# Latent stage of a two-layer encoder on 8 cores: order of the input transfers, a small inverse root, order of the last chunk's squares

### What does this kernel compute?

```python
def _rms_norm(x, g):
    xf = x.astype(jnp.float32)
    y = xf * lax.rsqrt(jnp.mean(xf * xf, axis=-1, keepdims=True) + NORM_EPS)
    return (y * g.astype(jnp.float32)).astype(x.dtype)

def _mla_mixer(x, w_in, q_norm, kv_norm, w_uq, w_ukv, w_o):
    ...
    h = x @ w_in
    c_q, c_kv, k_rope, gate = jnp.split(
        h, [A_Q_LORA, A_Q_LORA + A_KV_LORA, A_Q_LORA + A_KV_LORA + A_ROPE], axis=-1)
    q = (_rms_norm(c_q, q_norm) @ w_uq).reshape(B, S, A_HEADS, A_QK)
    kv = (_rms_norm(c_kv, kv_norm) @ w_ukv).reshape(B, S, A_HEADS, A_NOPE + A_VDIM)
    ...
    o = _mla_attention(q_nope, q_rope, k_nope, k_rope, v).reshape(B, S, A_WIDTH)
    return (o * jax.nn.silu(gate)) @ w_o
```

### What was edited?

Three things are done in the latent stage.

- SP issues the transfers of x first. Own weights, the rotary tables of the keys, masks, and the tables and weights of the next stage follow behind x; each rotary table has a wait on the rotation two chunks before, and GpSimd waits for its own table only.
- DVE turns the sums (128x512, from PSUM) in blocks of 32x32, so that every 32nd column holds all of them. ACT takes the root of those 16 columns, DVE the reciprocal of 128x16, and DVE turns that back, read with a broadcast over 32 columns, into the 128x512 tile. PE's wait on the bank of the sums is now for the first turn instead of for the root.
- For the last chunk the squares come before the splitting of the latent of the chunk ahead of it.

```diff
+    rms_t = at("rms_t", 139, [P, CH])
+    root_s, inverse_s = small("root", 16, [P, CH // 32]), small("inverse", 18, [P, CH // 32])
...
             def load_table(c):
-                sp.dma_start(key_turn[:, c, :], key_turn_in[:, c * CH:(c + 1) * CH]).then_inc(table_in, 16)
+                need(sp, rk_parts, c - 1)
+                sp.dma_start(key_turn[:, c, :], key_turn_in[:, c * CH:(c + 1) * CH]).then_inc(table_in[c % 2], 16)
...
             for j in range(XR, NCH * KD):
                 load_x(j)
-                if j >= XR + 2 and j % 2 == 0 and (j - XR - 2) // 2 < NCH:
-                    load_table((j - XR - 2) // 2)
-                if j >= 2 * KD and j % 4 == 3 and (j - 2 * KD) // 4 < 3:
-                    load_own((j - 2 * KD) // 4)
-                if j == 2 * KD + 6:
-                    sp.dma_start(ident[:, :], ident_in).then_inc(consts_in, 16)
-                    sp.dma_start(query_mask[ROPE:, :], query_mask_in).then_inc(mask_in, 16)
-                if j == 3 * KD + 1:
-                    sp.dma_start(mask_raw[ROPE:, :], key_mask_in).then_inc(mask_in, 16)
-                if j in (3 * KD + 5, 3 * KD + 6):
-                    a = j - 3 * KD - 5
-                    sp.dma_start(query_table[a * ROPE:(a + 1) * ROPE, :, :], key_table_in[:, :, Q0:]).then_inc(consts_in, 16)
-            for o in range(3, NOWN):
+                if j % KD == 0:
+                    load_table(j // KD - 2)
+                if j == NCH * KD - 3:
+                    load_own(0)
+            load_own(1)
+            load_table(NCH - 2)
+            for o in range(2, OR):
                 load_own(o)
-                if o == OR - 1:
-                    sp.dma_start(u_raw[:, :], w_u[0]).then_inc(u_loaded, 16)
-                    sp.dma_start(up_raw[:, :], w_up[0]).then_inc(up_loaded, 16)
+            load_table(NCH - 1)
+            sp.dma_start(query_mask[ROPE:, :], query_mask_in).then_inc(mask_in, 16)
+            sp.dma_start(mask_raw[ROPE:, :], key_mask_in).then_inc(mask_in, 16)
+            sp.dma_start(u_raw[:, :], w_u[0]).then_inc(u_loaded, 16)
+            sp.dma_start(up_raw[:, :], w_up[0]).then_inc(up_loaded, 16)
+            for a in range(2):
+                sp.dma_start(query_table[a * ROPE:(a + 1) * ROPE, :, :], key_table_in[:, :, Q0:]).then_inc(consts_in, 16)
+            sp.dma_start(ident[:, :], ident_in).then_inc(consts_in, 16)
+            for o in range(OR, NOWN):
+                load_own(o)
...
-                pool.wait_ge(table_in, 16 * NCH)
+                pool.wait_ge(table_in[c % 2], 16 * (c // 2 + 1))
...
             def sum_squares(g):
                 pe.wait_ge(sq_split, g + 1)
                 if 0 < g < NCH:
-                    pe.wait_ge(rms_done, g)
+                    pe.wait_ge(sum_turned, g)
...
-            def kv_rms(c):
-                act.wait_ge(ssq_done, c + 1)
-                need(act, c_done, c * KT)
-                if c == 0:
+            def rms_root(g):
+
+                act.wait_ge(sum_turned, g + 1)
+                need(act, rinv_k, 2 * g - 1)
+                if g == 0:
                     act.wait_ge(consts_set, 2)
-                nc.scalar.activation(rms[:, :], bank[6][:, :], ACT.Sqrt, bias=eps[:, 0:1], scale=1.0 / KV_LORA).then_inc(rms_done, 1)
+                n, of = sq_width(g), KV_LORA if g < NCH else Q_LORA
+                sums_of = rms_t[:, 0:n].rearrange("p (b t) -> p b t", t=32)[:, :, 0]
+                nc.scalar.activation(root_s[:, 0:n // 32], sums_of, ACT.Sqrt, bias=eps[:, 0:1], scale=1.0 / of).then_inc(rms_done, 1)
...
-            kv_high(NCH - 2)
             kv_squares(NCH - 1)
...
             square_high(NCH - 1)
+            kv_high(NCH - 2)
             key_move(NCH - 2)
...
+            def sum_turn(g):
+
+                dve.wait_ge(ssq_done, g + 1)
+                need(dve, rms_done, g)
+                n = sq_width(g)
+                nc.vector.transpose(rms_t[:, 0:n], bank[6 if g < NCH else 7][:, 0:n]).then_inc(sum_turned, 1)
+
+            def rms_inverse(g, out_):
+                n = sq_width(g)
+                dve.wait_ge(rms_done, g + 1)
+                need(dve, rinv_k, 2 * g)
+                nc.vector.reciprocal(inverse_s[:, 0:n // 32], root_s[:, 0:n // 32]).then_inc(rinv_k, 1)
+                dve.wait_ge(rinv_k, 2 * g + 1)
+                nc.vector.transpose(out_, inverse_s[:, 0:n // 32].unsqueeze(2).broadcast_to([P, n // 32, 32])).then_inc(rinv_k, 1)
+                dve.wait_ge(rinv_k, 2 * g + 2)
...
-                dve.wait_ge(rms_done, c + 1)
-                nc.vector.reciprocal(rms[:, :], rms[:, :]).then_inc(rinv_k, 1)
-                dve.wait_ge(rinv_k, c + 1)
+                need(dve, c_done, c * KT)
+                rms_inverse(c, rms[:, :])
...
                 if c > 0 and k == 1:
+                    sum_turn(c - 1)
+                if c > 0 and k == 2:
                     kv_norm(c - 1)
...
-            kv_low(NCH - 2)
             kv_read_out(NCH - 1)
...
             square_low(NCH - 1)
+            kv_low(NCH - 2)
+            sum_turn(NCH - 1)
             kv_norm(NCH - 1)
...
             own_low(6)
+            sum_turn(NCH)
             own_low(7)
-            dve.wait_ge(rms_q_done, 1)
-            nc.vector.reciprocal(rms_q[:, :], rms_q[:, :]).then_inc(rinv_k, 1)
-            dve.wait_ge(rinv_k, NCH + 1)
+            rms_inverse(NCH, rms_q[:, :])
```

More of the change, by code:

```diff
@@ L237, in build @@
     own_read = sem("own_read")
-    consts_in, gain_in, table_in, consts_set = sem("consts_in"), sem("gain_in"), sem("table_in"), sem("consts_set")
+    consts_in, gain_in, table_in, consts_set = sem("consts_in"), sem("gain_in"), sems("table_in", 2), sem("consts_set")
     mask_in, mask_done = sem("mask_in"), sem("mask_done")
@@ L245, in build @@
     sq_adds = lambda g: g * (KT - 1) if g <= NCH else NCH * (KT - 1) + QT - 1
+    sum_turned = sem("sum_turned")
     rms_done, rinv_k, c_done, c_hi, ckv_split = sem("rms_done"), sem("rinv_k"), sem("c_done"), sem("c_hi"), sem("ckv_split")
-    rms_q_done, cq_done, cq_hi_done, cq_split = (sem(x) for x in ("rms_q_done", "cq_done", "cq_hi_done", "cq_split"))
+    cq_done, cq_hi_done, cq_split = (sem(x) for x in ("cq_done", "cq_hi_done", "cq_split"))
     rk_low, rk_parts, rk_sum, rk_hi, kr_split = (sem(x) for x in ("rk_low", "rk_parts", "rk_sum", "rk_hi", "kr_split"))
@@ L641, in _ @@
             pe.wait_ge(kv_read, NCH)
-            pe.wait_ge(rms_done, NCH)
-            pe.wait_ge(rms_q_done, 1)
+            pe.wait_ge(sum_turned, NCH + 1)
             for st in STEPS:
@@ L993, in _ @@
                     key_swap(c - 1)
-                    kv_rms(c - 1)
+                    rms_root(c - 1)
                 if j + LEAD < NCH * KD:
@@ L1010, in _ @@
             square_high(NCH - 1)
+            kv_high(NCH - 2)
             key_move(NCH - 2)
             key_swap(NCH - 1)
-            kv_rms(NCH - 1)
+            rms_root(NCH - 1)
             key_high(NCH - 2)
@@ L1028, in _ @@
             own_high(7)
-            act.wait_ge(ssq_done, NCH + 1)
-            nc.scalar.activation(rms_q[:, :], bank[7][:, 0:NQ], ACT.Sqrt, bias=eps[:, 0:1], scale=1.0 / Q_LORA).then_inc(rms_q_done, 1)
+            rms_root(NCH)
             nc.scalar.preload_act_table_set("silu_and_others")
```

### What did one profiled run look like?

One profiled execution on the slowest core, in us unless ns is written; L12 is line 12 of the kernel. 1 busy time (PEld: TensorE's weight loads), 2 busy tenths in 40 slices (PEclk: granted clock), 3 DMA queues, 4 the chain that ended last, 5 costly groups with the idle time before them and its releaser, 6 DMA issues.

```text
span 582.3 us, 9090 instructions; the slowest of 8 cores (578.8 to 582.3 us)
## 1 busy us (share of the span) xinstructions
PE 568.0 (98%) x3325; PEld 508.2 (87%) x3325; DVE 398.3 (68%) x739; ACT 337.7 (58%) x721; POOL 169.1 (29%) x222
## 2 busy tenths in 40 slices
PE   8999999999999999999999999999999999999994
PEld 6887799988898898998999988988888899999873
DVE  4788888245575755756655757557687697589877
ACT  5756767344563744644536647445674367798750
POOL 0013244141265320527212453312210000056622
PEclk9999999999999999999999999999999999999998
DMA  8999033000220200201101104007109495354001
GB/s 236 309 231 265 9 109 109 9 24 1 61 58 15 54 10 1 83 15 29 27 10 56 28 13 37 2 1 223 66 11 258 175 285 184 103 153 127 18 1 72
DMA packets 21273, 50.64 MB, mean 87 GB/s; under 512 B 2383, under 2 KB 8111, under 8 KB 21039
## 3 DMA queue, kind: packets, MB, share of 16 engines
q1 hardware_dynamic: 21087, 49.91, 30.7%
q10 hardware_dynamic: 144, 0.16, 0.1%
HBM read 45.87 MB, written 4.19 MB: 86 GB/s over the span
## 4 chain that ended last, share of the span: by engine, by line
PE 82%; DVE 8%; ACT 3%; DMA 3%; issue 1%; POOL 1%; SPq 1%; DVEq 0%; ACTq 0%
PE bank L77 18%; PE bank L79 17%; PE bank L78 17%; PE bank L714 7%; PE bank L705 4%; PE bank L704 4%; PE bank L701 4%; PE bank L702 4%; PE bank L703 4%; DMA x_raw<-in_x_t 3%; DVE rms L1300 1%; DVE x_lo L1261 1%; DVE ptb_lo L1261 1%; POOL prob_b L529 1%; DVE prob_b L1526 1%
## 5 line engine op out<-in xcount | busy, mean ns | idle before, releaser
L485 POOL TENSOR_SCALAR prob<-prob,rinv 128x512 f32<-128x512 f32 x88 | 56.9, 666 | 143.3 <-DVE rinv L1421 143.0
L1261 DVE TENSOR_TENSOR pt_lo<-bank,pt_hi 128x384 fp32r<-128x384 f32 (+1 forms) x120 | 65.0, 547 | 23.4 <-ACT pt_hi L916 20.8
L916 ACT ACTIVATE pt_hi<-bank 128x384 fp32r<-128x384 f32 (+1 forms) x120 | 57.3, 485 | 39.5 <-PE bank L714 38.8
L1405 DVE TENSOR_REDUCE mx<-bank 128x1 f32<-128x512 f32 x96 | 61.7, 654 | 26.3 <-PE bank L705 25.9
L1095 ACT ACTIVATE prob<-bank,nmax 128x512 f32<-128x512 f32 x88 | 57.7, 659 | 33.8 <-DVE nmax L1412 33.7
L714 PE MATMUL bank<-ident,prob 128*128 128x128 f32 x329 | 55.7, 273 | 0.4 <-DVE pt_lo L1261 0.3
L77 PE MATMUL bank<-pt_hi,v_hi 128*128 128x384 f32 (+1 forms) x120 | 49.0, 408 | 0.2
L714 PEld LDWEIGHTS bank<-ident,prob 128*128 128x128 f32 x329 | 41.0, 139 | 7.3 <-issue 2.6
L1261 DVE TENSOR_TENSOR w_lo<-w_raw,w_hi 128x1024 fp32r<-128x1024 f32 (+1 forms) x36 | 39.2, 1116 | 7.3 <-ACT w_hi L916 7.0
L916 ACT ACTIVATE k_hi<-bank 128x512 fp32r<-128x512 f32 x32 | 19.2, 600 | 39.9 <-PE bank L79 39.0
L79 PE MATMUL bank<-pt_hi,v_lo 128*128 128x384 f32 (+1 forms) x120 | 40.2, 335 | 0.0
(11 more groups left out here) (231 smaller groups left out, 1669.0 us busy)
## 6 DMA issues: line engine op xcount, KB each, us to landing
w_raw<-in_w_ring SPq DMA_DIRECT2D x32, 512.0 KB, 4.9
x_raw<-in_x_t SPq DMA_DIRECT2D x32, 256.0 KB, 8.6
own_raw<-in_w_own SPq DMA_DIRECT2D x11, 512.0 KB, 4.2
bias_line<-line_sb SPq DMA_DIRECT2D x5, 576.0 KB
u_raw<-in_w_u SPq DMA_DIRECT2D x8, 320.0 KB, 3.4
bias<-bias_line SPq DMA_DIRECT2D x8, 256.0 KB, 3.8
up_raw<-in_w_up SPq DMA_DIRECT2D x4, 448.0 KB, 3.8
x_own<-in_x_rows SPq DMA_DIRECT2D x3, 512.0 KB, 11.7
```

The costliest lines, as they stand in the source:

```text
L916: copy = lambda out_, in_: nc.scalar.activation(out_, in_, ACT.Copy)
L1261: return tt(dst, src, r(hi), ALU.subtract)
L1405: nc.vector.reduce_max(mx[:, block_no(h, i) % 2, kb:kb + 1], bank[kb][:, 0:width(i, kb)], AX.X).then_inc(max_done, 1)
```

### What were the times without the change?

| what | us |
|---|---|
| median of 3 runs (583.84 to 601.59) | 585.2 |
| profiled execution, its own time | 584.35 |
| its span on the slowest core (the 8 cores: 578.8 to 582.3) | 582.3 |
| PE busy (share of the span) | 568.0 (98%) |
| DVE busy | 398.3 (68%) |
| ACT busy | 337.7 (58%) |
| POOL busy | 169.1 (29%) |
| latent stage, 0 to 128 us: PE busy | 124.31 |

### Did it help?

Run time went up by 2.9%.

The changed kernel took 601.35 us (median of 6 runs, 600.9 to 601.6) beside 593.06 us of the kernel before (6 runs, 583.84 to 601.59): a ratio of 1.0287, with an interval of 1.0264 to 1.0311, slower. This ratio sets three runs of the changed kernel, in which cores on each half of the chip had a lower granted clock, against three runs of the kernel before that are too short for such a core (583.84, 584.51 and 585.2 us); the other three of before took 600.92 to 601.59 us. So the first thing to read is the view of the cores.

A forecast was written before the change was run, and what follows sets the result against it. The prediction took the matrix engine, busy for 568.0 of the 582.3 us, to set the end. Nearly all of 2.3 us lost should come back: 585.2 - 2.3 = 582.9 us; it predicted 582.8 us, range 580.8 to 585.0 us.

The forecast's parts named there:

- a stage that ends earlier moves the end by as much: After the latent stage: the rest is matmul work without gaps, so the 2.3 us saved would shorten the whole kernel equally.
- The gain: Matrix engine between 10 and 69 us: nearly all of the 2.3 us lost at three places should come back.
- The three waits of the matrix engine: Between 10 and 69 us, waits of 0.8, 0.6 and 0.4 us; from start to start of matmuls about 2.3 us lost.
- The chain of root and inverse: Per chunk, root on ScalarE (0.69 us) and 128x512 reciprocal on VectorE (3.35 us): from 4.0 to about 1.7 us.
- The turns: Each turn of 128x512 was estimated at 0.69 us, the time another 128x512 operation takes.
- the small operations: The small root and the small reciprocal were estimated at 0.3 us together.
- VectorE is freed: VectorE was to be busy about 2 us less per chunk.
- The last x tile lands some 5 us sooner: With x first in the queues, the last tile lands some 5 us sooner, and the third chunk's squares with it.
- ScalarE's 10.0 us of waiting for x: After 30 us ScalarE waits 10.0 us for x, because own weights and tables fill the queues.
- The 3.35 us reciprocal: The 128x512 reciprocal on VectorE; next x tiles, squares and latent queue behind it and the root, causing all three waits.
- The other side: Tables waiting for rotations hold first own weights past 66 us; matrix engine stands some 4 us, kernel about 587 us.

### Why was the prediction wrong on the time and right on the stage?

**The main cause of the 601.35 us is the granted clock of pairs of cores, which falls in the kernel before as well; no effect of the change on it shows.** A pair is cores 0 and 1, 2 and 3, 4 and 5, or 6 and 7. In the profiled execution cores 2 and 3 ran at 0.81 of the 2.4 GHz level from 11 to 172 us and ended at 599.3 us; the six others ended at 578.5 to 579.3 us. The fall at 11.15 us on core 2 comes ahead of the first instruction that the change moves (14.2 us). The kernel before loses its clock about as often. Counted by cores that end at 598 us or later, which is called hit early here, it was 52 of 208 pairs of the kernel before and 8 of 32 of the changed kernel's on one chip, 81 of 92 and 83 of 100 on another, and the medians were 601.63 us for both on the first, 615.93 and 615.71 us on the second. That the first six runs of the changed kernel all had a pair hit, and only three of the six of before, is taken for the draw: with 38 of 52 runs of the kernel before hit on the first chip, six in a row have an estimated chance of about one in seven. Repeated on that chip, the changed kernel also gave a run with no pair hit, of 582.78 us. On 14 of the 20 traced cores of the changed kernel that were hit early the fall comes by 11.2 us; on the other six it comes at 14.1 to 17.0 us, and for those the counts speak and not the trace. A small rise of the odds by the change is not excluded by 32 pairs.

**The step that failed** was "a stage that ends earlier moves the end by as much", with a sum that put a lower clock at nothing and a range of 580.8 to 585.0 us that held only executions with all eight cores at full clock. The time is that of the slowest of eight cores, and a core hit early ends at about 599.5 us in either kernel, which makes a run of about 601 us or more. All eight cores kept full clock in 14 of 52 runs of the kernel before and 1 of 8 of the changed kernel on the first chip, and in none of 23 and of 25 on the second. The table ahead of the prediction already had a run of 601.59 us, and the prediction passed it over.

**The gain, about 2.3 us to 582.8 us (585.2 - 2.3 is 582.9), was right in size for cores at full clock.** The one run of the changed kernel with all cores at full clock took 582.78 us, which meets the figure closer than one run can show; the 14 such runs of before on that chip took 582.97 to 586.10 us, with a median of 585.1 us. The cores show the gain better: the median full-clock core ended 1.6 us earlier (579.3 beside 580.9 us, timed together) and the slowest full-clock core of an execution 2.7 us earlier (580.0 beside 582.7 us).

**The three waits of the matrix engine (0.8, 0.6 and 0.4 us) come back:** held; on a full-clock core none of them is left.

**The chain of root and inverse falls from 4.0 to 1.7 us:** its busy time fell to 2.0 us. From the start of its first operation to the end of its last, with the gaps between them, 3.9, 3.2, 2.3 and 2.3 us pass in the four chunks on core 0, against 4.1 us in each before. The turns were sized right (0.72 and 0.71 us, estimated at 0.69), the small operations too low (0.32 + 0.25 us, estimated at 0.3 together). VectorE is freed of 3.35 - 0.72 - 0.25 - 0.71 = 1.7 us per chunk and not of 2.

**The last x tile lands some 5 us sooner:** its split by ScalarE starts 6.0 us sooner (48.9 instead of 54.9 us on core 0), and ScalarE's 10.0 us of waiting for x after 30 us are gone. This part weighs most: with the order of the transfers alone the median full-clock core took 579.4 us, with the small root alone 580.4 us, beside 579.3 us with all and 580.9 us before. The 3.35 us reciprocal, behind which the prediction put all three waits, does not hold up the matrix engine once x comes early: with the order of the transfers alone none of the three is left on any core of the profile. So the size of the gain came out, but the weights of its two causes were the other way round.

**The other side, own weights held back in the single queue:** it did not happen; no wait of the matrix engine on own weights shows on a full-clock core.

**The gain does not show on cores hit early.** On the first chip these ended at 599.55 us with the change (10 cores hit early only) and at 599.6 us without (72 cores). That the other engines simply catch up, because a matmul of 512 columns starts every 0.265 us there and no longer every 0.227 us, is argued and not shown: no hit core of the unaltered kernel before was traced. In the trace of the kernel before without its warm-up matmuls the cores hit early have none of the three waits, but neither have its cores that kept full clock in that stage, so it does not decide this.

**What stays open** is why a pair is hit. Leaving out the warm-up matmuls from the changed kernel took early hits to 0 of 24 pairs on one chip (60 of 240 with them, both kernels), but in the kernel before on the other chip 21 of 28 were hit early without them.

### What carries over to other kernels?

Read the granted clock and span of each core before any other row: a gain of 2 us in one stage cannot be judged by a median that is set by cores that lost 20 us to the clock. Compare the cores that kept full clock, over enough executions, and count how often each kernel is hit, on the same chip, before a fall of the clock is put down to a change. When a run in the table lies far above its neighbours, it belongs in the forecast as a case with its own chance.

### What did the runs show of the hardware that was not expected?

- The clock fell for pairs of cores, not for dies: in one execution cores 2 and 3 had a mean of 0.945 while 0 and 1 had 0.996 and 0.997. A pair hit can be 0 and 1, 2 and 3, 4 and 5, or 6 and 7.
- It came back under load: on core 2 the clock was 1.00 again from 172 us with the matrix engine busy for 7.99 of 8 us. Some pairs were hit again behind 430 us (mean 0.86 from there to 560 us).
- Chips differ: 52 of 208 pairs of the kernel before were hit early on one, 81 of 92 on another, and its median went from 601.63 to 615.93 us.
- The granted clock does not tell all. Without warm-up matmuls the first products of 512 columns start 0.43 us apart on core 0, where they start 0.227 us apart later at full clock, while the column reads 1.00 up to 10 us; that is about the pace of the 1.2 GHz level:

```profile
5.79 0.63 PE L581 MATMUL bank<-x_hi,wkv_hi 128*128 128x512 f32 x1
6.22 1.06 PE L584 MATMUL bank<-x_hi,wkv_lo 128*128 128x512 f32 x2
7.08 0.63 PE L585 MATMUL bank<-x_hi,w_rope 128*128 128x512 f32 x1
```

- VectorE turned 128x512 from PSUM in 0.717 us, and the same with each value read 32 times over in 0.712 us; the reciprocal of 128x512 took 3.35 us, that of 128x16 0.25 us.
